# Paged attention with both halves of the past side by side on the partitions

**Profile.** One profiled execution on the slowest core, in us unless ns is written; L12 is line 12 of the kernel. 1 busy time (PEld: TensorE's weight loads), 2 busy tenths in 40 slices (PEclk: granted clock), 3 DMA queues, 4 the chain that ended last, 5 costly groups with the idle time before them and its releaser, 6 DMA issues. The chain is left out here.

```text
span 2154.4 us, 27922 instructions
## 1 busy us (share of the span) xinstructions
PE 1941.5 (90%) x10946; PEld 1696.6 (79%) x10946; DVE 1195.8 (56%) x1720; ACT 479.4 (22%) x789; POOL 517.5 (24%) x277
## 2 busy tenths in 40 slices
PE   6998999889999898799948979999999999999985
PEld 6997444445667897689827968999999999999984
DVE  7785588856756437723313578454445445444537
ACT  4021222124444523212212233001001101100011
POOL 3330011010000127821003532322322323223220
PEclk9999999989999999899979989999999999999997
DMA  5215222110000213400072211111111111111102
GB/s 161 84 40 86 88 88 88 44 59 1 1 1 1 90 41 110 146 33 18 0 285 99 77 52 40 40 49 39 39 49 39 41 46 39 49 39 39 49 14 83
DMA packets 42712, 128.37 MB, mean 60 GB/s; under 512 B 12464, under 2 KB 18736, under 8 KB 40016
## 3 DMA queue, kind: packets, MB, share of 16 engines
q1 hardware_dynamic: 40128, 105.72, 14.7%
q0 software_dynamic: 1792, 18.88, 2.3%
q10 hardware_dynamic: 720, 2.79, 0.4%
HBM read 118.81 MB, written 8.56 MB: 59 GB/s over the span
## 5 line engine op out<-in xcount | busy, mean ns | idle before, releaser
L252 POOL CAST w_hi<-raw 128x1024 fp32r<-128x1024 f32 x114 | 136.2, 1195 | 1184.6 <-PE ps L281 621.2
L281 PE MATMUL ps<-xo_hi,w_hi 128*128 128x384 f32 (+1 forms) x1248 | 295.3, 335 | 36.9 <-DVE xo L2458 16.3
L254 POOL TENSOR_TENSOR w_lo<-raw,w_hi 128x1024 fp32r<-128x1024 f32 x114 | 300.8, 2638 | 9.1
L281 PE MATMUL ps<-xo_lo,w_hi 128*128 128x384 f32 (+1 forms) x1248 | 291.5, 331 | 0.0
L281 PE MATMUL ps<-xo_hi,w_lo 128*128 128x384 f32 (+1 forms) x1248 | 291.0, 331 | 0.0
L281 PEld LDWEIGHTS ps<-xo_hi,w_hi 128*128 128x128 f32 x1248 | 219.3, 190 | 43.8 <-issue 35.9
L281 PEld LDWEIGHTS ps<-xo_lo,w_hi 128*128 128x128 f32 x1248 | 219.7, 190 | 0.2
L281 PEld LDWEIGHTS ps<-xo_hi,w_lo 128*128 128x128 f32 x1248 | 219.1, 190 | 0.0
L2413 DVE TENSOR_TENSOR ffn_g_prompt<-ffn_g_prompt,ffn_rstd 128x1024 f32<-128x1024 f32 x22 | 67.8, 3082 | 208.8 <-ACT ffn_g_sample L2293 208.8
L2458 DVE TENSOR_TENSOR xo<-ps,xo 128x768 f32<-128x768 f32 (+1 forms) x160 | 108.4, 719 | 134.1 <-PE ps L281 134.1
L378 DVE SCALAR_TENSOR_TENSOR x<-u_prompt,vecs,x 128x1024 f32<-128x1024 f32 x120 | 163.1, 1359 | 0.0
(11 more groups left out here) (326 smaller groups left out, 3281.9 us busy)
## 6 DMA issues: line engine op xcount, KB each, us to landing
raw<-in_units SPq DMA_DIRECT2D x128, 512.0 KB, 3.2
xs_keys<-in_cache_k_t SPq DMA_DIRECT2D x8, 1024.0 KB, 10.0
xs_vals<-in_cache_v_t SPq DMA_DIRECT2D x16, 512.0 KB, 12.7
x<-in_x_t SPq DMA_DIRECT2D x8, 544.0 KB, 9.0
out_y_t<-x SPq DMA_DIRECT2D x2, 1792.0 KB, 6.6
out_old<-in_x_t ACTq DMA_DIRECT2D x5, 544.0 KB, 3.7
out_old<-in_x_t SPq DMA_DIRECT2D x3, 544.0 KB, 7.0
mla_wq<-in_w_q_t SPq DMA_DIRECT2D x1, 1536.0 KB, 9.0
```

What stands on the lines that cost most here:

```text
L252: nc.gpsimd.tensor_copy(K.w_hi[:, s, :], K.raw[:, s, :]).then_inc(K.hi_done[s], 1)
L254: nc.gpsimd.tensor_tensor(K.w_lo[:, s, :], K.raw[:, s, :], K.w_hi[:, s, :].bitcast(F32), ALU.subtract).then_inc(K.split_done[s], 1)
L281: mm = nc.tensor.matmul(out(at, n), w, x(k, at, n), start=first and k == 0 and p == 0, stop=last and k == len(tiles) - 1 and p == 2)
```

**Starting point.**

- time, median of 3 runs (lowest, highest): 2154.58 us (2151.07, 2155.91)
- profiled execution: 2156.27 us, span 2154.4 us
- PE (TensorE matmul) busy: 1941.5 us, 90%
- DVE (VectorE) busy: 1195.8 us, 56%
- ACT (ScalarE) busy: 479.4 us, 22%
- POOL (GpSimd) busy: 517.5 us, 24%
- scores of the first sequence done, to prompt attention: about 235.7 to 448.5 us of the span

**Computes.**

```python
past_c = cache_kv_latent[l][page_table].reshape(DB, n_past, KV_LORA)
past_pe = cache_k_rope[l][page_table].reshape(DB, n_past, QK_ROPE)
...
s = (jnp.einsum('bqhl,btl->bhqt', ql, c_keys, preferred_element_type=jnp.float32)
     + jnp.einsum('bqhr,btr->bhqt', qp, pe_keys, preferred_element_type=jnp.float32)) * ATTN_SCALE
s = jnp.where(pos[:, None] >= k_pos[None, :], s, NEG_INF)
pr = jax.nn.softmax(s, axis=-1).astype(c_keys.dtype)
return jnp.einsum('bhqt,btl->bqhl', pr, c_keys)
```

```python
full = jnp.concatenate([buf, u], axis=1)
y = lax.conv_general_dilated(full, w[:, None, :], window_strides=(1,), padding='VALID',
                             dimension_numbers=('NWC', 'WIO', 'NWC'),
                             feature_group_count=u.shape[-1]) + b
```

**Patch.** The scores of the first half of the past go to PSUM partitions 0 to 63, those of the second half to partitions 64 to 127, in two banks instead of four, and the matmuls of the two halves alternate. The maximum and the sum of each row are found per half on 128 partitions and joined by small copies between partitions. The probabilities of both halves are transposed together (8 transposes of 128x128 instead of 16 of 64x128), the attend alternates between the halves, and the two halves of the output are added while they are turned, by a matmul with a stacked identity (`fold`). Of the four page copies that VectorE made for each sequence, two (groups 5 and 6) go to ScalarE, after its exponential. In the paged stage the samples' taps move to GpSimd, as two instructions each (a tensor_scalar product and a tensor_tensor addition, with a wait between); in the front stage they stay on VectorE, but each block runs all its prompt taps and then all its sample taps. The order of the matmuls within a bank also lets the turning of the output come after one of two banks instead of two of four.

```diff
@@ -356,29 +356,31 @@
     K.fed += fed
-def conv_taps(nc, K, dve, tapped, base, first, last):
+def conv_taps(nc, K, engine, ops, tapped, base, first, last, part, product=None):
     for t in range(first, last):
         k, w = divmod(t, CONV_W)
-        cv = K.x[:, KU + k, 0:SEQ]
-        cv_s = K.x[:, KU + k, SEQ:T].rearrange("p (b s) -> p b s", b=DEC_B)
-        u = K.u_prompt[:, k, w:w + SEQ]
-        u_s = K.u_sample[:, k * DEC_B:(k + 1) * DEC_B, w:w + DEC_S]
-        scale, done = vec(K, "w_dw", k * CONV_W + w), 2 * (t - base)
+        if part == "prompt":
+            cv, u = K.x[:, KU + k, 0:SEQ], K.u_prompt[:, k, w:w + SEQ]
+        else:
+            cv = K.x[:, KU + k, SEQ:T].rearrange("p (b s) -> p b s", b=DEC_B)
+            u = K.u_sample[:, k * DEC_B:(k + 1) * DEC_B, w:w + DEC_S]
+        scale = vec(K, "w_dw", k * CONV_W + w)
         if w == 0:
-            bias = vec(K, "b_dw", k)
-            nc.vector.tensor_scalar(cv, u, scale, bias, ALU.mult, ALU.add).then_inc(tapped, 1)
-            nc.vector.tensor_scalar(cv_s, u_s, scale, bias, ALU.mult, ALU.add).then_inc(tapped, 1)
+            ops.tensor_scalar(cv, u, scale, vec(K, "b_dw", k), ALU.mult, ALU.add).then_inc(tapped, 1)
             continue
         if t > base:
-            dve.wait_ge(tapped, done - 1)
-        nc.vector.scalar_tensor_tensor(cv, u, scale, cv, ALU.mult, ALU.add).then_inc(tapped, 1)
-        if t > base:
-            dve.wait_ge(tapped, done)
-        nc.vector.scalar_tensor_tensor(cv_s, u_s, scale, cv_s, ALU.mult, ALU.add).then_inc(tapped, 1)
+            engine.wait_ge(tapped, t - base)
+        if product is None:
+            ops.scalar_tensor_tensor(cv, u, scale, cv, ALU.mult, ALU.add).then_inc(tapped, 1)
+            continue
+        made, n = product[0], t - base - sum(1 for other in range(base, t) if other % CONV_W == 0)
+        ops.tensor_scalar(product[1], u, scale, None, ALU.mult).then_inc(made, 1)
+        engine.wait_ge(made, n + 1)
+        ops.tensor_tensor(cv, cv, product[1], ALU.add).then_inc(tapped, 1)
...
         def _(dve):
+            def front_taps(first, last):
+                conv_taps(nc, K, dve, nc.vector, tapped, 0, first, last, "prompt")
+                conv_taps(nc, K, dve, nc.vector, tapped_s, 0, first, last, "samples")
...
             dve.wait_ge(taken[1], 1)
-            conv_taps(nc, K, dve, tapped, 0, 0, 4)
+            front_taps(0, 4)
             gate_in(1)
...
-        ACT_GROUPS, DVE_GROUPS = [0, 1, 2, GROUPS - 1, GROUPS], list(range(3, GROUPS - 1))
+        ACT_GROUPS, DVE_GROUPS = [0, 1, 2, *range(5, GROUPS + 1)], [3, 4]
...
-        scores = K.ps[0:R, 0:BANK, :].rearrange("p a b -> p (a b)")
+        LOWER, UPPER = slice(0, R), slice(R, 2 * R)
+        scores = K.ps[:, 0:BANK // 2, :].rearrange("p a b -> p (a b)")
         prob_banks = [K.ps[:, 6, :], K.ps[:, 5, :]]
         last = K.ps[:, 7, :]
-        o_acc, s_new = last[0:R, 0:KV_LORA], last[0:R, 256:256 + SAMPLE]
+        o_acc, s_new = last[:, 0:KV_LORA], last[LOWER, 256:256 + SAMPLE]
...
                 else:
-                    pool.wait_ge(attended, b - 1)
+                    pool.wait_ge(attended, 2 * b - 2)
                 gather_pages(pool, K, b, past[b % 2], past_rope[b % 2])
+                conv_taps(nc, K, pool, nc.gpsimd, tapped_s, FRONT_TAPS, TAPS_AT[b - 1], TAPS_AT[b], "samples", product)
+            conv_taps(nc, K, pool, nc.gpsimd, tapped_s, FRONT_TAPS, TAPS_AT[DEC_B - 1], TAPS, "samples", product)
...
             def score(b, between=None):
                 copied(b, GROUPS)
-                copied(b, GROUPS - 2)
+                copied(b, DVE_GROUPS[-1])
                 pe.wait_ge(staged, 2 * b + 2)
-                for c in range(BANK):
-                    at = slice(c * 512, (c + 1) * 512)
-                    nc.tensor.matmul(scores[:, at], q_rope[:, c * R:(c + 1) * R], rope_t[:, :], start=True, stop=False)
+                for c in range(BANK // 2):
+                    halves = [(rows, c + BANK // 2 * n) for n, rows in enumerate((LOWER, UPPER))]
+                    for rows, d in halves:
+                        nc.tensor.matmul(K.ps[rows, c, :], q_rope[:, d * R:(d + 1) * R], rope_t[:, :], start=True,
+                                         stop=False)
                     for l in range(KC):
-                        nc.tensor.matmul(scores[:, at], q_lat[:, l, :], lat_t[:, l, at], start=False, stop=l == KC - 1)
-                    if c == 1 and between is not None:
+                        for rows, d in halves:
+                            mm = nc.tensor.matmul(K.ps[rows, c, :], q_lat[:, l, :], lat_t[:, l, d * 512:(d + 1) * 512],
+                                                  start=False, stop=l == KC - 1)
+                    if c == 0 and between is not None:
                         between()
...
                 for h in range(2):
-                    for j in range(PER_ROW // 2):
-                        t = h * (PER_ROW // 2) + j
-                        mm = nc.tensor.transpose(prob_banks[h][:, j * R:(j + 1) * R], prob[:, t * P:(t + 1) * P],
-                                                 K.ident[0:R, 0:R])
+                    for j in range(BANK):
+                        t = h * BANK + j
+                        mm = nc.tensor.transpose(prob_banks[h][:, j * P:(j + 1) * P], prob[:, t * P:(t + 1) * P],
+                                                 K.ident[:, :])
...
-                for t in range(PER_ROW):
-                    if t == PER_ROW // 2:
+                for t in range(2 * BANK):
+                    if t == BANK:
                         pe.wait_ge(dve_probs, b + 1)
-                    at = token(t) * KV_LORA
-                    nc.tensor.matmul(o_acc, prob_t[:, t * R:(t + 1) * R], past[s][:, at:at + KV_LORA], start=t == 0,
-                                     stop=False)
-                nc.tensor.matmul(o_acc, prob_new[:, :], new_rows[:, :], start=False, stop=True).then_inc(attended, 1)
+                    for n, rows in enumerate((LOWER, UPPER)):
+                        at = token(t + 2 * BANK * n) * KV_LORA
+                        mm = nc.tensor.matmul(o_acc[rows], prob_t[:, t * P + n * R:t * P + (n + 1) * R],
+                                              past[s][:, at:at + KV_LORA], start=t == 0, stop=n == 1 and t == 2 * BANK - 1)
+                mm.then_inc(attended, 1)
+                nc.tensor.matmul(o_acc[LOWER], prob_new[:, :], new_rows[:, :], start=False, stop=True).then_inc(attended, 1)
...
                 for l in range(KC):
-                    mm = nc.tensor.transpose(o_turn[:, l * R:(l + 1) * R], o[:, l * P:(l + 1) * P],
-                                             K.ident[0:R, 0:R])
+                    mm = nc.tensor.matmul(o_turn[:, l * R:(l + 1) * R], o[:, l * P:(l + 1) * P], fold[:, :],
+                                          start=True, stop=True)
                 mm.then_inc(o_turned, 1)
...
-                nc.scalar.activation(prob[:, 0:PAST], scores, ACT.Exp, bias=tops[:, 2:3], scale=SCALE,
+                nc.scalar.activation(prob[:, :], scores, ACT.Exp, bias=tops[:, 3:4], scale=SCALE,
                                      accum_out=sums[:, 0:1]).then_inc(exped, 1)
-                nc.scalar.activation(prob[:, PAST:], s_new, ACT.Exp, bias=tops[:, 2:3], scale=SCALE,
-                                     accum_out=sums[:, 1:2]).then_inc(exped, 1)
+                nc.scalar.activation(prob_tail[:, :], s_new, ACT.Exp, bias=tops[LOWER, 3:4], scale=SCALE,
+                                     accum_out=sums[LOWER, 1:2]).then_inc(exped, 1)
...
             def step(b, s, more):
-                dve.wait_ge(scored, b + 1)
+                dve.wait_ge(scored, 2 * b + 2)
                 nc.vector.tensor_tensor(s_new, s_new, mask[:, b * SAMPLE:(b + 1) * SAMPLE], ALU.add
                                         ).then_inc(new_masked, 1)
                 nc.vector.tensor_reduce(tops[:, 0:1], scores, AX_X, ALU.max).then_inc(tops_found, 1)
                 dve.wait_ge(new_masked, b + 1)
-                nc.vector.tensor_reduce(tops[:, 1:2], s_new, AX_X, ALU.max).then_inc(tops_found, 1)
-                dve.wait_ge(tops_found, 2 * b + 2)
-                nc.vector.tensor_scalar(tops[:, 2:3], tops[:, 0:1], tops[:, 1:2], -SCALE, ALU.max, ALU.mult
+                nc.vector.tensor_reduce(tops[LOWER, 1:2], s_new, AX_X, ALU.max).then_inc(tops_found, 1)
+                dve.wait_ge(tops_found, 4 * b + 2)
+                nc.vector.tensor_copy(tops[LOWER, 2:3], tops[UPPER, 0:1]).then_inc(tops_found, 1)
+                dve.wait_ge(tops_found, 4 * b + 3)
+                nc.vector.tensor_tensor(tops[LOWER, 2:3], tops[LOWER, 2:3], tops[LOWER, 1:2], ALU.max
+                                        ).then_inc(tops_found, 1)
+                dve.wait_ge(tops_found, 4 * b + 4)
+                nc.vector.tensor_scalar(tops[LOWER, 3:4], tops[LOWER, 0:1], tops[LOWER, 2:3], -SCALE, ALU.max, ALU.mult
```

(120 more changed lines are left out.)

**Outcome.** Faster: a run takes 1.4% less time than it did.

The changed kernel takes 2124.3 us (four runs, 2121.04 to 2126.13) against 2155.1 us: the ratio is 0.9856, 95% interval 0.9844 to 0.9867, or 30.8 us less. The forecast was 2150 us with a range of 2138 to 2163: the right direction, the gain a seventh of what it is.

The account below looks back on a forecast made before the run. The prediction took VectorE to carry the paged step, with TensorE's saving mostly idle time. Seven steps plus 6 us, first score minus 5.5, last attend minus 5 summed to minus 4.5 us: 2150 us, range 2138 to 2163.

Parts of the forecast that it names:

- the first score: Paged stage, before the first step: the faster score, hidden by nothing, gives 5.5 us back.
- the last attend: End of the paged stage: the faster attend, with few taps beside it, gives 5 us back.
- GpSimd's additions give back about 0.2 us each: Paged steps: GpSimd's tensor_tensor shuts VectorE out, so twelve additions a step each return about 0.2 us where taps run.
- Each step restarts slowly, priced at 1 us: Paged steps: TensorE's gap grows to some 6 us, its transposes then run slowly, priced at 1 us a step.
- VectorE, not TensorE, carries the step: Paged stage: VectorE is busy 23.6 of 27.0 us per sequence; TensorE hands it the scores with little time to spare.
- the vanished wait: Paged steps: VectorE's wait for the scores disappears; netted into the warm step, with no size of its own.
- The shorter maximum and exponential are taken back by added small operations and copies: Paged softmax: about 2 us saved before the taps, taken back by three small dependent operations and two more ScalarE copies.
- Net of these, a warm step is about unchanged, seven steps cost 6 us: Paged steps: a warm step stays about unchanged; the slow transposes make seven steps plus 6 us.
- the halves run together at all: Paged score and attend: halves on different output partitions overlap; attend falls to about 3.6 us, score from 11 to about 6.
- the prompt tap alone: Paged stage, VectorE: a prompt tap waiting for the one before takes about 1.30 us, against 1.39 for a pair.

**Why the prediction had the sign right and the size wrong.**

The main cause: between the probabilities and the next scores TensorE (attend, score) and VectorE (scaling, taps) work side by side, and the next step starts when both are done. In the kernel before the two branches were about equally long; TensorE's ended last, and VectorE waited only about 1 us a step for the scores (5.8 us in six waits). The change shortens both. Relieving one alone gives little or nothing: with the samples' taps moved to GpSimd as the only change the kernel took 2154.9 us, and with the whole change but the two halves of the past made to run one after the other, in score and attend, 2153.8, both level with the 2155.1 us of before. With the halves together but the samples' taps on VectorE it took 2143.5. With both it takes 2124.3, the step falling from 26.86 to 23.86 us.

The forecast added up minus 4.5 us: plus 6 for seven steps, minus 5.5 for the first score, minus 5 for the last attend. The two ends came out as forecast. The seven steps gave minus 21, 27 us away from the forecast, and the first of the next points is 17 of these.

- **GpSimd's additions give back about 0.2 us each.** This is the step that failed: twelve additions a step made it 2.4 us a step, 17 us over the seven steps, and nothing was given back. The term kept VectorE's branch as long as before, so that TensorE's shorter one could buy nothing. With this term at nothing the forecast's own sum comes to about 2133 us. It was taken from one large case in the front stage, where a GpSimd tensor_tensor of 2.41 us made a tap of 1.27 us last 3.44. Beside the small ones five taps take 6.55 us, and the same 6.55 with the samples' taps left out altogether, which leaves the time at 2122.5 us. It is GpSimd that waits: its 0.32 us additions take 1.1 to 1.4 beside taps. The Trainium skill, "SBUF — State Buffer", Terms, calls the port pair of the two engines an exclusive lock that blocks the loser for the full instruction; GpSimd's stretched additions agree, and no run here shows why VectorE does not lose in its turn.
- **Each step restarts slowly, priced at 1 us** (the sum took 6 us for seven steps, 0.8 each). The mechanism was right, the place and the size wrong. TensorE's gap before the rest of the page transposes was forecast at 6 us in one piece; it is two gaps, in one step of the changed kernel 2.41 us (the late gathered pages) and 1.70 us (VectorE's copy). Behind the first, 12 transposes take 2.92 us at a granted clock of 0.50, which is 1.2 GHz, but VectorE is at its taps meanwhile. Behind the second the 16 transposes take 2.60 us at 1.00, 2.4 GHz, in four of six steps and 3.4 us in the other two, about 0.3 us a step. With the samples' taps back on VectorE the 16 take 3.06 to 3.77 us in all six steps; in the step with a gap of 3.68 us the granted clock behind it was 0.50, and mask to first tap took 9.65 us instead of 7.8. The Trainium skill, "TensorE: Matmul & The Clock Gate", Part 1, has the array at either 1.2 or 2.4 GHz by how busy it was; the granted 0.50 and 1.00 of these stretches agree. So moving the taps saves more than their own 1.2 us a step: VectorE's wait for the probabilities falls too, from 3.9 to 2.7 us, and the step from 26.13 to 23.86. How much of this wait any kernel pays varies (with the samples' taps left out it was 3.2 us), and what decides it isn't shown.
- **"VectorE, not TensorE, carries the step", so TensorE's saving mostly becomes idle time.** Wrong for the kernel before, right for the changed one. It was read from busy sums: 23.6 us of 27.0 for VectorE. But VectorE waited for the scores in each step, and relieved of the samples' taps alone it only waited longer, 1.7 us a step instead of 1.0. This cost the forecast little, since its sum had the vanished wait in it. The saving on TensorE is idle time only beyond VectorE's own length: with only the score's halves in turn the kernel stays at 2124.1 us, with the attend's in turn as well it is at 2153.8. The attend and the score became about 9 us shorter (7.1 to 3.7 us, 11.2 to about 6), and the step 3.0; the attend's part was enough for that, and whether the score's alone would be wasn't tried.
- **The shorter maximum and exponential are taken back by added small operations and copies.** Mis-sized by a little: from the mask to the first tap 0.5 us was left (8.3 to 7.8 us in the two steps compared). This part was not tried alone.
- **Net of these, a warm step is about unchanged, seven steps cost 6 us.** Measured: 3.0 us less a step, 21 us, so 3.8 us a step beside the forecast: 2.4 from the additions, about 0.5 each from the restart and the softmax, 0.2 from the attend's wait, the rest not accounted for. In two steps compared (26.6 and 23.9 us), the wait for the scores accounts for 0.7, the attend's wait for 0.2, the taps for 1.3 and the softmax before the taps for 0.5. The mean over seven steps is 0.3 more. Two of the steps before took 27.9 us, because TensorE waited there 1.5 us for ScalarE behind a table load of 1.28 us; after the change no step waits for it.
- **Right:** the first score, which nothing hides, 5.5 us forecast and 5.7 found, 5.3 of which the halves in turn take back; the last attend with its few taps, 5 and 4.8; the halves run together at all, 7.12 to 3.67 us for the attend; the prompt tap alone, 1.30 and 1.31.

**What to carry to other kernels.**

Where two engines pass work in a ring, busy shares don't say which one holds the step: read the wait at the handover, and if it is short, both nearly do. A change that relieves one then shows little (0 and 0.7 us a step here), where both together gave 3.0, so before such a change is thrown out, price it beside the other. An engine made faster in a ring also makes the gaps of its neighbour longer or shorter; if the neighbour's clock falls in such a gap, a microsecond can count twice, as the samples' taps did here (1.2 us of their own, 2.3 us in the step). And a cost read from one long instruction (2.2 us on a tap) need not scale down to short ones (nothing that shows): price it from a row of the size that the change will run, or give it a range that includes zero.

**What the runs showed of the hardware that was not expected.**

- Short GpSimd instructions (128x64, 0.32 to 0.45 us alone) stretch to between 1.1 and 1.4 us beside VectorE's two-input taps without lengthening these, whereas a GpSimd instruction of 2.41 us had held one back by 2.2 us (3.44 instead of 1.27).
- Matmuls of one half of the output partitions start ahead of earlier ones of the other half. With the score's halves in turn, the small matmuls onto the lower partitions (L1652, L1654) come behind all of L1646 in the program; three of the last records of L1646, on the upper partitions, start after them in the profile:

```profile
374.51 0.59 PE L1646 MATMUL ps<-v,paged_q_lat 128*64 128x512 f32 x1
374.52 0.33 PE L1652 MATMUL ps<-paged_new_rope_t,paged_q_rope 128*64 128x64 f32 x2
374.69 0.40 PE L1654 MATMUL ps<-c,paged_q_lat 128*64 128x64 f32 x4
374.94 1.45 PE L1646 MATMUL ps<-v,paged_q_lat 128*64 128x512 f32 x3
```

  The Trainium skill, "TensorE: Matmul & The Clock Gate", Part 3, The mechanism, has matmuls start strictly in program order; these starts, 374.52 and 374.69 before 374.94 us, differ from it.
